# Side sums of the attention heads moved to GpSimd and behind the attention, and a new order at the turns between blocks

**Trace summary.** One profiled execution on the slowest core, in us unless ns is written; L12 is line 12 of the kernel. 1 busy time (PEld: TensorE's weight loads), 2 busy tenths in 40 slices (PEclk: granted clock), 3 DMA queues, 4 the chain that ended last, 5 costly groups with the idle time before them and its releaser, 6 DMA issues. The chain is left out here.

```text
span 1191.0 us, 14103 instructions
## 1 busy us (share of the span) xinstructions
PE 1163.4 (98%) x5386; PEld 960.7 (81%) x5386; DVE 723.5 (61%) x923; ACT 474.0 (40%) x737; POOL 516.2 (43%) x298
## 2 busy tenths in 40 slices
PE   8999998989999999999999999999999999999998
PEld 6888886878888888888888887667888888888886
DVE  3786358674556556578447835866365556556673
ACT  5211347553223222375553334755422322225642
POOL 4744535656444444200567433136744454441004
PEclk9999999999999999999999999989899999999999
DMA  7899702536887323366654252025478853234663
GB/s 272 300 329 333 244 4 71 179 119 240 308 289 249 134 92 102 99 192 194 215 227 141 89 175 73 19 82 184 141 250 297 288 188 104 90 96 148 194 195 117
DMA packets 73459, 210.40 MB, mean 177 GB/s; under 512 B 5523, under 2 KB 5779, under 8 KB 73024
## 3 DMA queue, kind: packets, MB, share of 16 engines
q1 hardware_dynamic: 69496, 196.45, 49.0%
q10 hardware_dynamic: 3912, 13.27, 3.2%
HBM read 176.12 MB, written 34.89 MB: 177 GB/s over the span
## 5 line engine op out<-in xcount | busy, mean ns | idle before, releaser
L443 POOL TENSOR_TENSOR w_lo<-w_raw,w_hi 128x1024 fp32r<-128x1024 f32 (+1 forms) x191 | 461.8, 2428 | 565.5 <-ACT w_hi L598 563.4
L1520 PE MATMUL ps<-h_hi,w_hi 128*128 128x512 f32 (+1 forms) x1008 | 385.9, 383 | 4.9 <-DVE h_lo L1053 4.9
L598 ACT ACTIVATE w_hi<-w_raw 128x1024 fp32r<-128x1024 f32 x252 | 258.0, 1033 | 326.7 <-DMA w_raw<-weights 205.5
L1521 PE MATMUL ps<-h_lo,w_hi 128*128 128x512 f32 (+1 forms) x1008 | 384.3, 381 | 0.0
L1522 PE MATMUL ps<-h_hi,w_lo 128*128 128x512 f32 (+1 forms) x1008 | 384.1, 381 | 0.0
L1520 PEld LDWEIGHTS ps<-h_hi,w_hi 128*128 128x128 f32 x1008 | 191.7, 190 | 41.2 <-DVE h_lo L1053 5.4
L1521 PEld LDWEIGHTS ps<-h_lo,w_hi 128*128 128x128 f32 x1008 | 191.6, 190 | 35.6 <-issue 0.2
L1522 PEld LDWEIGHTS ps<-h_hi,w_lo 128*128 128x128 f32 x1008 | 191.7, 190 | 35.3
L1221 DVE TENSOR_TENSOR prod<-work,ps 128x512 f32<-128x512 f32 x44 | 30.3, 688 | 194.5 <-ACT work L803 194.5
L1522 PE MATMUL ps<-w_hi,prod_r 128*128 128x512 f32 x308 | 119.9, 389 | 0.0
L803 ACT ACTIVATE work<-ps 128x512 f32<-128x512 f32 x44 | 26.3, 598 | 223.5 <-PE ps L1522 223.5
(11 more groups left out here) (173 smaller groups left out, 1417.8 us busy)
## 6 DMA issues: line engine op xcount, KB each, us to landing
w_raw<-weights SPq DMA_DIRECT2D x140, 512.0 KB, 3.4
stage<-fold_w SPq DMA_DIRECT2D x22, 1024.0 KB, 7.8
fold_t<-stage SPq DMA_DIRECT2D x22, 1024.0 KB, 5.2
w_raw<-fold_t SPq DMA_DIRECT2D x40, 512.0 KB, 4.2
w_raw<-fold_w SPq DMA_DIRECT2D x30, 512.0 KB, 3.7
stage<-fold_o SPq DMA_DIRECT2D x8, 1024.0 KB, 8.0
fold_ot<-stage SPq DMA_DIRECT2D x8, 1024.0 KB, 5.3
w_raw<-fold_ot SPq DMA_DIRECT2D x16, 512.0 KB, 3.9
```

The lines of the kernel that those rows point to most:

```text
L443: nc.gpsimd.tensor_tensor(w_lo[:, c % RING, 0:n], w_raw[:, c % RING, 0:n], w_hi[:, c % RING, 0:n].bitcast(F32), ALU.subtract).then_inc(lo_ ...
L598: nc.scalar.activation(w_hi[:, c % RING, 0:n], w_raw[:, c % RING, 0:n], ACT.Copy).then_inc(hi_done, 1)
L1520: mm(to, held[0], moved[0], start=start, stop=False, skip_group_check=more)
L1521: mm(to, held[0], moved[1], start=False, stop=False, skip_group_check=more)
```

**Timings so far.**

| what | value |
| --- | --- |
| time, median of 3 runs | 1194.06 us (1193.56 to 1194.11) |
| profiled execution, own time | 1193.1 us |
| span of the profile | 1191.0 us |
| TensorE matmul busy | 1163.4 us (98%) |
| TensorE weight load busy | 960.7 us (81%) |
| VectorE busy | 723.5 us (61%) |
| ScalarE busy | 474.0 us (40%) |
| GpSimd busy | 516.2 us (43%) |
| mean granted TensorE clock | 0.99 |
| w_lo by GpSimd, line 443 | 191 operations, mean 2428 ns, 461.8 us busy |
| w_lo by VectorE, line 1247 | 60 operations, mean 1131 ns, 65.5 us busy |
| w_hi by ScalarE, 128x1024, line 598 | 252 operations, mean 1033 ns |
| s4 by VectorE, 128x256, line 1114 | 8 operations, median 424 ns |
| one 128x512 matmul behind another | 0.227 us from start to start |
| granted clock of 250 to 260 us and of 840 to 850 us | 0.83 each |

**Task.**

```
for layer in range(2):
    hn = rms_norm(x, norm_mix_pre[layer])
    m = even_mixer(hn, ...) if layer == 0 else odd_mixer(hn, ...)   # heads side by side, then @ w_out
    x = x + rms_norm(m, norm_mix_post[layer])
    hn = rms_norm(x, norm_ffn_pre[layer])
    gu = hn @ ffn_w_in[layer]; g, u = split(gu)
    x = x + rms_norm((silu(g) * u) @ ffn_w_out[layer], norm_ffn_post[layer])
```

**Change tried.** GpSimd now makes s1, s2 and s4 for places 4 and 5 of each layer (`early_sums`) from copies in SBUF, for which ScalarE copies these two heads too (`late_raw`). VectorE makes the sums of places 6 and 7 after the attention loop (`last_sums`), s2 as one operation over both, and then the low parts as three operations over all four places; ScalarE's high parts of s1, s2, s4 are three operations over all places. GpSimd holds its further low parts until these are done. In boundaries 1 and 3 GpSimd waits for pre-norms ahead of two low parts and makes one low part between two post-norm steps; ScalarE makes one high part earlier. TensorE's turns 0 and 1 move ahead of parts of the last product. Deletions that the listing above shows whole are cut.

```diff
@@ -145,10 +145,12 @@
     return None
-def sums_of_heads(hd):
-
-    place = hd % KT
-    return 3 * (KH * (hd // KT) + place - KH + 1)
+KR = KH + 2
+def raws_of_heads(hd):
+    return KR * (hd // KT) + hd % KT + 1
 def fout(c):
@@ -242,9 +244,10 @@
                 stages[stage_at(g)] = arena(f"stage_{stage_at(g)}", [P, 4, SEQ], stage_at(g))
         out_rows = arena("out_rows", [P, TILES, DIM], 74)
-        head_raw, side_raw, side_r = [], [], []
-        for layer, (raw_at_kib, side_kib) in enumerate(((0, (8, 32, 48, 16)), (0, (16, 8, 24, 48)))):
+        head_raw, late_raw, side_raw, side_r = [], [], [], []
+        for layer, (raw_at_kib, late_kib, side_kib) in enumerate(((0, 58, (8, 32, 48, 16)), (0, 56, (16, 8, 24, 48)))):
             head_raw.append(arena(f"head_raw{layer}", [P, KH, SEQ], raw_at_kib))
+            late_raw.append(arena(f"late_raw{layer}", [P, KR - KH, SEQ], late_kib))
             side_raw.append([arena(f"side_raw{layer}{n}", [P, KH, 2, 2 * P], at) for n, at in enumerate(side_kib)])
             side_r.append([arena(f"side_r{layer}{n}", [P, KH, 2, 2 * P], at, F32R) for n, at in enumerate(side_kib)])
         S3_, S1_, S2_, S4_ = range(4)
@@ -328,6 +331,7 @@
         raw_copied, head_summed, out_hi, out_ready = (
             sem(n) for n in ("raw_copied", "head_summed", "out_hi", "out_ready"))
         third_summed, third_hi, third_ready = (sem(n) for n in ("third_summed", "third_hi", "third_ready"))
+        early_summed = sem("early_summed")
         folded, vec_lo = sem("folded"), sem("vec_lo")
         sides_done, side_hi, side_ready = sem("sides_done"), sem("side_hi"), sem("side_ready")
         first_copied, merged, first_row = sem("first_copied"), sem("merged"), sem("first_row")
@@ -502,13 +506,17 @@
                     post_rstds(b, 1)
                     pre_rstds(b, 0)
                     pre_rstds(b, 1)
+                    pool.wait_ge(normed, 4 * b + 2)
                     low(c0 + 1)
                     half_eps(b, 2, 4)
                     post_rstds(b, 2)
+                    low(c0 + 2)
                     post_rstds(b, 3)
-                    low(c0 + 2)
                     pre_rstds(b, 2)
                     pre_rstds(b, 3)
+                    pool.wait_ge(normed, 4 * b + 4)
                     low(c0 + 3)
                     return
                 half_eps(b)
@@ -525,21 +533,47 @@
                         low(c0 + t)
                         pre_rstds(b, t)
-            def third_sides(layer):
-
...
+            def third_sum(layer, k):
+                raw, side = head_raw[layer], side_raw[layer][S3_]
+                pool.wait_ge(raw_copied, KR * layer + k + 1)
+                nc.gpsimd.tensor_tensor(side[:, k, 1, :], raw[:, k, 2 * P:SEQ], raw[:, k, 0:2 * P],
+                                        ALU.subtract).then_inc(third_summed, 1)
+            def third_low(layer, k):
+                side, held = side_raw[layer][S3_], side_r[layer][S3_]
+                pool.wait_ge(third_hi, KH * layer + k + 1)
+                nc.gpsimd.tensor_tensor(held[:, k, 1, :], side[:, k, 1, :], held[:, k, 0, :].bitcast(F32),
+                                        ALU.subtract).then_inc(third_ready, 1)
+            def early_sums(layer, k):
+                raw, late, n = head_raw[layer][:, k, :], late_raw[layer][:, k, :], 6 * layer + 3 * k
+                s1, s2, s4 = (side_raw[layer][i][:, k, 1, :] for i in (S1_, S2_, S4_))
+                pool.wait_ge(raw_copied, KR * layer + KH + k + 1)
+                nc.gpsimd.tensor_tensor(s1, late[:, 0:2 * P], raw[:, 0:2 * P], ALU.add).then_inc(early_summed, 1)
+                pool.wait_ge(early_summed, n + 1)
+                nc.gpsimd.tensor_tensor(s2, s1, raw[:, 2 * P:SEQ], ALU.subtract).then_inc(early_summed, 1)
+                pool.wait_ge(early_summed, n + 2)
+                nc.gpsimd.tensor_tensor(s4, late[:, 2 * P:SEQ], s2, ALU.subtract).then_inc(early_summed, 1)
+            def heads(layer, between):
+                third_sum(layer, 0)
+                third_sum(layer, 1)
+                third_low(layer, 0)
+                between(0)
+                third_sum(layer, 2)
+                third_low(layer, 1)
+                between(1)
+                third_sum(layer, 3)
+                third_low(layer, 2)
+                third_low(layer, 3)
+                early_sums(layer, 0)
+                between(2)
+                early_sums(layer, 1)
+                pool.wait_ge(out_ready, 3 * (layer + 1))
             own(nc.gpsimd.memset(minus_half[:], -0.5))
             pre_rstds(0, 0)
@@ -565,16 +599,17 @@
                 y = ret_y_rows[:, h, :].rearrange("p (t d) -> p t d", d=HEAD)
                 pool.wait_ge(ret_normed, h + 1)
                 nc.gpsimd.tensor_tensor(y, y, ret_gate[:, :, h * HEAD:(h + 1) * HEAD], ALU.mult).then_inc(ret_y, 1)
-            third_sides(0)
-            lows(OUT0 + 3, FIN0)
+            pool.wait_ge(ret_y, RET)
+            heads(0, lambda n: low(OUT0 + 3 + n))
+            lows(OUT0 + 6, FIN0)
             boundary(1)
             lows(FIN0 + AHEAD, FOUT0)
             lows(FOUT0, FOUT0 + 6)
             lows(FOUT0 + 36, V1)
             boundary(2)
             lows(V1 + AHEAD, OUT1 + 6)
-            third_sides(1)
-            lows(OUT1 + 6, FIN1)
+            heads(1, lambda n: low(OUT1 + 6) if n == 2 else None)
+            lows(OUT1 + 7, FIN1)
             boundary(3)
             lows(FIN1 + AHEAD, FOUT1)
             lows(FOUT1, FOUT1 + 6)
@@ -683,12 +718,13 @@
                     sums(0, False, True)
                     sums(1, False, True)
                     high(c0 + 1)
+                    if b != 2:
+                        high(c0 + 2)
                     turned_high(b, 0)
                     if b != 2:
                         half_squares(b, (2, 3))
+                        sums(2, True, False)
                         turned_high(b, 1)
-                        sums(2, True, False)
-                        high(c0 + 2)
                         sums(3, True, False)
                         high(c0 + 3)
                         sums(2, False, True)
@@ -730,29 +766,25 @@
                 layer, place = hd // KT, hd % KT
                 act.wait_ge(head_done, hd + 1)
                 nc.scalar.activation(h_hi[:, hd % KT, :], ps[:, 5 + 2 * (hd % 2), :], ACT.Copy).then_inc(head_hi, 1)
-                if place < KH:
-                    nc.scalar.activation(head_raw[layer][:, place, :], ps[:, 5 + 2 * (hd % 2), :],
-                                         ACT.Copy).then_inc(raw_copied, 1)
+                if place < KR:
+                    raw = head_raw[layer][:, place, :] if place < KH else late_raw[layer][:, place - KH, :]
+                    nc.scalar.activation(raw, ps[:, 5 + 2 * (hd % 2), :], ACT.Copy).then_inc(raw_copied, 1)
                 if 0 < place <= KH:
                     side_highs(hd - 1)
             def side_highs(hd):
                 layer, place = hd // KT, hd % KT
-                if place < KH:
-                    act.wait_ge(third_summed, KH * layer + place + 1)
...
+                act.wait_ge(third_summed, KH * layer + place + 1)
+                nc.scalar.activation(side_r[layer][S3_][:, place, 0, :], side_raw[layer][S3_][:, place, 1, :],
+                                     ACT.Copy).then_inc(third_hi, 1)
+            def project_out(layer, c0, c1):
+                act.wait_ge(early_summed, 6 * (layer + 1))
+                for i, n in enumerate((S2_, S1_, S4_)):
+                    act.wait_ge(head_summed, 5 * layer + (3, 3, 5)[i])
+                    nc.scalar.activation(side_r[layer][n][:, :, 0, :], side_raw[layer][n][:, :, 1, :],
                                          ACT.Copy).then_inc(out_hi, 1)
-
-            def project_out(layer, c0, c1):
-
-                side_highs(KT * layer + KT - 2)
-                side_highs(KT * layer + KT - 1)
                 highs(c1, c0 + 10)
                 act.wait_ge(chunk_used, c0 + 4)
                 for t in range(2):
@@ -925,8 +957,7 @@
                 1: lambda: copy_moba_v(2), 2: lambda: squares_of(3), 4: lambda: head_high(RET_PLACE[0]),
                 5: lambda: head_high(RET_PLACE[1]), 6: lambda: copy_moba_v(3),
                 11: lambda: head_high(RET_PLACE[2]), 15: lambda: head_high(RET_PLACE[3]), 17: load_gains,
-                8: lambda: high(OUT0 + 4), 13: lambda: high(OUT0 + 5), 18: lambda: high(OUT0 + 6), 20: lambda: high(OUT0 + 7),
-                16: lambda: side_highs(KH), 19: lambda: side_highs(KH + 1)})
+                8: lambda: high(OUT0 + 4), 13: lambda: high(OUT0 + 5), 18: lambda: high(OUT0 + 6), 20: lambda: high(OUT0 + 7)})
             project_out(0, OUT0, OUT0 + 8)
             boundary(1)
             ffn(0)
...
@@ -1091,35 +1121,31 @@
             def head_low(hd):
                 vec.wait_ge(head_hi, hd + 1)
-                if hd % KT < KH:
-                    vec.wait_ge(raw_copied, KH * (hd // KT) + hd % KT + 1)
```

(69 more changed lines are left out.)

**After the run.** New time over old: 0.990, so faster.

The changed kernel takes 1181.3 us (median of 4 runs, 1180.9 to 1181.95) against 1193.81 us before in the same comparison (1191.26 to 1194.11): ratio 0.990, 95% interval 0.9883 to 0.9918. The profiled span fell from 1191.0 to 1178.8 us, 12.2 us.

A forecast was written before the change was run, and what follows sets the result against it. The prediction took TensorE, busy 98% of the span, as the bound. Turns 7, attention 3 and clock 5 us make 15, less 1 us lost after attention, net 14 us: 1180 us, range 1173 to 1188.

The forecast's parts named there:

- the levers named: Whole kernel: TensorE's idle time and slow-clock stretches, with two VectorE-GpSimd collisions, in layer 1's attention and at the block turn.
- 3 us of waits there: Attention: about 3 of TensorE's 5.2 us of waits before transposes go once the sums leave VectorE's loop.
- The mechanism: Layer 1's attention: a VectorE sum took 2.42 us beside a GpSimd low part, usually 0.42, and TensorE then idled.
- 1 us lost behind the attention: Output projection: a chain of some 5 us must fit under product 1's 5.4 us; 1 us lost over both layers.
- 7 of 9 us at the turns: Turns of blocks 1 and 3: waits on h_lo (4.9 us) and out_rows (4.1 us) nearly all go, say 7 us.
- the 5 us forecast: TensorE's clock: about 5 of 8.5 us lost come back, since shorter gaps should not all trigger the drop.
- 8.5 us lost in the kernel before: Slow-clock stretches: 3.4 + 1.7 us lost in two of them, with two more at 0.83, 8.5 us in all.
- net 14 us: Whole kernel: gains of 15 us at turns, in attention and from the clock, less 1 us lost after attention.

**Why the time came out right and its terms did not.**

The forecast was 1180 us, the measurement 1181.3, and the levers named were the right ones: collisions between VectorE and GpSimd, and TensorE's clock behind its idle time. But the sum came out by errors that offset each other, and that it came so close is in part luck.

**The main cause.** The edits of boundaries 1 and 3 (the earlier turns, ScalarE's earlier high part, GpSimd's two waits for pre-norms and its moved low part) carry the change. Put alone on the kernel before they give 1179.8 us, as much as the whole change, and a span of 1178.0 us. The other half of the change, the moved sums with the hold (GpSimd's wait until VectorE's low parts of the side sums are done), gives 1188.8 us alone, which the interval cannot tell from the kernel before. With both halves the span is 1178.8 us; it falls to 1172.8 us only without the hold. Inside the edits the two waits that hold GpSimd's low parts until VectorE's pre-norms are done carry about 5 us: without them the changed kernel takes 1187.0 us, and four of the eight pre-norms take 3.31 to 3.36 instead of 1.27 or 1.28 us. The Trainium skill ("SBUF — State Buffer", Who interferes with whom, and the summary rules of the page) says that a VectorE instruction with two SBUF inputs contends with a GpSimd instruction that reads SBUF, and that the later one blocks until the first is done. The trace agrees: a pre-norm that starts 0.10 us behind a low part of 2.38 us ends 1.08 us after it, near the 1.27 us that it takes alone.

**The sums gain in the attention, and their hold takes it back in the boundary.** The forecast had 3 us of waits there plus a share of the clock. With the sums moved, the end of the MoBA attention and its projection take 49.3 instead of 52.5 us, the end of the FoX attention and its projection 38.2 instead of 44.1 us, 9.1 us together. Of these, 1.7 and 1.3 us also came with the boundary edits alone, where the sums stood as before and the clock stayed higher, so some 6 us are the sums' own. The mechanism was right: keeping GpSimd off in layer 1 without moving any sum already brings that stage to 40.0 us, and a VectorE sum there from 2.42 to 0.43 us. The term left out a 1.8 us wait of TensorE for a side sum in the MoBA attention. It stood behind a collision too: the sum ahead of it took 2.36 us.

**The cost of holding GpSimd back was the step that failed.** The forecast took 1 us lost behind the attention, over both layers, and looked for it at the third product of the output projection. The chain of sums, high and low parts does fit: TensorE never waits for it. The price lies 20 us later. GpSimd idles for 10.41 us in the hold, makes eight low parts in a row, and starts the first post-norm's power at 239.22 us, 5 us behind the squares that it needs; turn 0 of boundary 1 then waits 3.55 us. With the hold removed and nothing else changed, the power comes at 235.16 us and the kernel takes 1174.6 us, ratio 0.9857 to before. The boundaries shrink by 5.3 and 1.5 us. The term was about 6 us by the spans (1178.8 - 1172.8).

**Nor did the 7 of 9 us at the turns come.** The forecast expected nearly all of TensorE's waits for pre-norms and for their low parts at the turns to go. These waits fell from 9.0 to 8.4 us only, and the cause is the same: turn 0, moved ahead of two parts of a product, meets a pre-norm made late by GpSimd. With turns 0 and 1 put back the time is 1180.6 us, the same. With GpSimd on time (the hold removed) the two waits are 1.2 + 2.4 = 3.6 us, so the term would have been 5.4 us.

**The clock gave more than the 5 us forecast.** TensorE was busy 6.5 us less for the same matmuls. 20.5 us at half clock became 3.4, which bounds the return at (20.5 - 3.4) / 2 = 8.5 us. The forecast counted 8.5 us lost in the kernel before; it passed over the stretch that starts at 205.6 us, with which the loss is 20.5 / 2 = 10.2 us. How much the clock gives also depends on which run of the kernel before one takes: its runs lie between 1186.8 us, at a mean clock of 0.996, and 1195.8 us, at 0.989.

**The sum, as measured:** less busy time gives 6.5 us and less idle time 5.7 us, together the 12.2 us of span. Against the forecast's net 14 us, the turns gave 6.4 us less (0.6 for 7) and the attention's waits for its transposes 0.6 less (2.4 for 3); the clock gave 1.5 more, the wait for a side sum 1.8 more and smaller waits 0.9 more; and the 1 us of cost does not stand by itself, since the cost of the hold came out as waits at the turns. By stages the boundary edits alone gain 10.1 us in the boundaries, the attention stages of the full change gain 9.1 us, and the hold takes 5.3 + 1.5 = 6.8 us back: 12.4 us.

What stays open: the order of GpSimd's low part between two post-norm steps and ScalarE's earlier high part were not tried alone, nor the earlier turns without the hold. In the profiled runs the two pre-norm waits save 4.7 us of TensorE's waiting and no half clock; what the clock adds in the other runs (5.7 us between the medians) was not separated.

**What to carry to other kernels.**

When an engine is held back to keep it off another's way, list what that engine has to deliver next in its program order and not only what the held work feeds: here the weights' low parts were in time, and a small operation behind them, the power of 0.56 us that the post-norm needs, was not. A wait that parks a helper engine should be as short as the one collision that it avoids; here the hold saved 0.5 us off the critical path and cost 6. Moving a step ahead on the bottleneck engine gained nothing here while its input was late, so look at the supplier first.

**What the runs showed of the hardware.**

- A VectorE operation with both inputs in SBUF and a GpSimd operation that reads SBUF did not run side by side: the later one waited. A pre-norm of 1.27 us took 3.36 us behind a low part of 2.38 us; a sum of 0.43 us took 2.42. In the kernel without the hold a wide sum of 0.69 us took 1.17 us behind a low part.
- It goes the other way too: a low part begun while VectorE's last wide low part ran took 2.94 us, where 2.40 is usual. VectorE's operations with one input in PSUM kept their 0.42 or 0.69 us beside running low parts.
- The same gap did not always cost the same clock. At the end of the MoBA attention, TensorE was busy for 7.42 or 7.43 us of the window from 200 to 210 us in three kernels (the one before, the one with the boundary edits alone, the one with GpSimd held in layer 1), with the same 1.8 us wait; the granted clock was 0.83 in the kernel before and 1.00 in the two others. The changed kernel without the hold, with no wait over 1.3 us after its start, had no such stretch before its end, and its four runs spread over 1.8 us (1173.91 to 1175.66), those of the kernel before over 9 us.
